# Two more weight units ahead of each expert loop, one of them in the norm's scale buffer

### Which function is being tuned?

```python
for i in range(DEPTH):                      # DEPTH = 2
    y = mla_mixer(x, ...) if i % 2 == 0 else mlstm_mixer(x, ...)
    x = layer_norm(DN_ALPHA * x + y, ln_g[i, 0], ln_b[i, 0])
    y = grouped_moe(x, router_w, router_b, w_gate[i], w_up[i], w_down[i])
    x = layer_norm(DN_ALPHA * x + y, ln_g[i, 1], ln_b[i, 1])

def grouped_moe(x, ...):                    # gate is zero but for the 2 experts of each token
    for e in range(N_EXPERTS):              # 16 experts, 1024 -> 512 -> 1024
        h = jax.nn.silu(x @ w_gate[e]) * (x @ w_up[e])
        y = y + gate[..., e:e + 1] * (h @ w_down[e])
```

### What does the change do?

SyncE loads units 16 and 17 ahead of the loop as well: unit 16 to 2048 floats of `arena` that lie just under the four ring slots, unit 17 to `ln_gb`, once the norm that read it is done. The ring then takes up at unit 18, in slot 0. The norm's scale and shift are loaded after the last expert unit and no longer before the loop. TensorE's first loop turn is written out ahead of the loop, since it alone reads the two extra places; the loop runs the rest. The ring's last units lie two slots on, and the mLSTM loads wait for two more used units each. ScalarE's `first_part(0)` moves from the start of its part of the norm to the place just before `first_part(1)`.

```diff
@@ -64,6 +64,7 @@
 RING = 12
 PAIR_UNITS = 12
 MOE_RING = 16
+ONCE = 2
 PAIRS_PER_TURN = math.lcm(PAIR_UNITS, MOE_RING) // PAIR_UNITS
 UNIT = 2048
 
@@ -268,7 +269,8 @@
             scT = h[:, 0:S]
             hT = v(FC, 2 * SLOTS)
             ye_half = v(FF)
-            assert v.at <= arena_floats - (MOE_RING - RING) * UNIT, v.at
+            once_at = arena_floats - (MOE_RING - RING + 1) * UNIT
+            assert v.at <= once_at, v.at
 
         class M:
             v = Carve()
@@ -381,6 +383,10 @@
             hi = INNER_HI[i % 3] if i < 2 * IC else OUT_HI[(i - 2 * IC) % 6]
             return ring[:, at:at + D], hi, w_lo[:, at:at + D]
 
+        def once(n):
+
+            return arena[:, E.once_at:E.once_at + UNIT] if n == 0 else ln_gb[:, :, :].rearrange("p a d -> p (a d)")
+
         def slot(u):
             if u < RING:
                 return ring[:, u * UNIT:(u + 1) * UNIT]
@@ -429,23 +435,32 @@
                 for n in order:
                     first_free(n)
                     load(slot(n), a["moe"][layer, n // PAIR_UNITS, n % PAIR_UNITS], LANDED[layer].format(n))
-                next_ln(2 * layer + 1)
+                sp.wait_ge(sem("ln_done"), LN_STEPS * (2 * layer + 1))
+                for i in range(ONCE):
+                    n = MOE_RING + i
+                    load(once(i), a["moe"][layer, n // PAIR_UNITS, n % PAIR_UNITS], f"once{i}_landed")
                 sp.wait_ge(sem(f"moe{layer}_rounds"), 1)
                 extra = extra_pairs(sp, layer)
+                first_refill = MOE_RING + ONCE
+                for at in range(MOE_RING):
+                    n = first_refill + at
+                    sp.wait_ge(sem(f"moe{layer}_used"), at + 1)
+                    load(slot(at), a["moe"][layer, n // PAIR_UNITS, n % PAIR_UNITS], LANDED[layer].format(at))
 
                 def refill(first_pair, units):
                     for j in range(units):
-                        n = MOE_RING + j
-
-                        sp.wait_ge(sem(f"moe{layer}_used"), first_pair * PAIR_UNITS + (j + 1))
+                        n = first_refill + MOE_RING + j
+
+                        sp.wait_ge(sem(f"moe{layer}_used"), first_pair * PAIR_UNITS + (n - MOE_RING + 1))
                         pair = (first_pair + n // PAIR_UNITS) % PAIRS
-                        sp.dma_start(slot(n % MOE_RING), a["moe"][layer, bass.ds(pair, 1), n % PAIR_UNITS]
-                                     .rearrange("a p n -> (a p) n")).then_inc(sem(LANDED[layer].format(n % MOE_RING)), 16)
+                        sp.dma_start(slot(j % MOE_RING), a["moe"][layer, bass.ds(pair, 1), n % PAIR_UNITS]
+                                     .rearrange("a p n -> (a p) n")).then_inc(sem(LANDED[layer].format(j % MOE_RING)), 16)
 
                 turn_units = PAIRS_PER_TURN * PAIR_UNITS
                 with sp.Fori(0, extra + (PAIRS - PAIRS_PER_TURN), PAIRS_PER_TURN) as first_pair:
                     refill(first_pair, turn_units)
-                refill(extra + (PAIRS - PAIRS_PER_TURN), turn_units - MOE_RING)
+                refill(extra + (PAIRS - PAIRS_PER_TURN), turn_units - first_refill - MOE_RING)
+                next_ln(2 * layer + 1)
                 return extra
 
             def mla_region_free(u):
@@ -478,7 +493,7 @@
 
             for u in range(M_UNITS):
                 if u < M_RING:
-                    sp.wait_ge(sem("moe0_used"), extra * PAIR_UNITS + PAIRS * PAIR_UNITS - MOE_RING + u + 1)
+                    sp.wait_ge(sem("moe0_used"), extra * PAIR_UNITS + (PAIRS * PAIR_UNITS - MOE_RING + ONCE + u + 1))
                 else:
                     mlstm_unit_used(u - M_RING)
                 load(slot(u % M_RING), a["mlstm"][u], LANDED[1].format(u % M_RING))
@@ -758,8 +773,6 @@
 
                 own.did(nc.scalar.activation(act_stats[:, 5:6], eps[:, :], ACT.Sqrt))
                 act.wait_ge(sem(s + "added"), TC)
-                if layer == 0:
-                    first_part(0)
                 ys = [bank[b][:, :] for b in LN.moe[1]]
                 spent = (E.h, E.ye_half)
                 for half in range(2):
@@ -785,6 +798,7 @@
             moe(0)
 
 
+            first_part(0)
             first_part(1)
             turned_x(1, 1)
             first_part(2)
@@ -1592,14 +1606,18 @@
                                   stop=False, skip_group_check=True)
                     return last
 
-                def expert_pair(first, c):
+                def expert_pair(first, c, first_turn):
 
                     g = first + c
 
                     def landed(u):
-                        rounds, at = divmod(c * PAIR_UNITS + u, MOE_RING)
+                        n = c * PAIR_UNITS + u
+                        if first_turn and MOE_RING <= n < MOE_RING + ONCE:
+                            pe.wait_ge(sem(f"once{n - MOE_RING}_landed"), 16 * (layer + 1))
+                            return once(n - MOE_RING)
+                        rounds, at = divmod(n if first_turn and n < MOE_RING else n - ONCE, MOE_RING)
                         pe.wait_ge(sem(LANDED[layer].format(at)),
-                                   first * PAIR_UNITS + 16 * (rounds + 1) + landed_before(layer, at))
+                                   first * PAIR_UNITS + (16 * (rounds + 1) + landed_before(layer, at)))
                         return slot(at)
 
 
@@ -1655,9 +1673,11 @@
                         add_half(t, 0)
                     pe.wait_ge(sem(s + "ye_half"), g + 1)
 
-                with pe.Fori(0, extra + PAIRS, PAIRS_PER_TURN) as first:
+                for c in range(PAIRS_PER_TURN):
+                    expert_pair(0, c, True)
+                with pe.Fori(PAIRS_PER_TURN, extra + PAIRS, PAIRS_PER_TURN) as first:
                     for c in range(PAIRS_PER_TURN):
-                        expert_pair(first, c)
+                        expert_pair(first, c, False)
                 pe.wait_ge(sem(s + "ye1"), extra + (PAIRS + 1))
                 for t in range(TC):
                     add_half(t, 1).then_inc(sem(s + "added"), 1)
```

### Where does the old version spend its time?

The page is one execution under the profiler, slowest core; times in us unless marked ns, Lnnn a source line. Parts: engine busy times, 40 slices in busy tenths (PEclk is TensorE's granted clock), DMA queues, the critical chain, the costliest instruction groups (busy, mean ns, idle before and its releaser), DMA issues.

```text
span 780.8 us, 10331 instructions
## 1 busy us (share of the span) xinstructions
PE 741.2 (95%) x3884; PEld 431.9 (55%) x3884; DVE 314.2 (40%) x651; ACT 193.4 (25%) x343; POOL 59.8 (8%) x111
## 2 busy tenths in 40 slices
PE   6999999999999999899999999979999999999984
PEld 2767454444344434379998997767544344434431
DVE  1526163212121112169886678866421122112215
ACT  0324021111011001066554665341210011001103
POOL 2040020000000000042221000001100000000000
PEclk9999999999999999999999999989999999999998
DMA  8956554999999999995332433059699999999992
GB/s 327 415 216 279 210 220 170 422 421 422 420 421 421 422 421 422 421 423 213 147 110 89 170 121 108 0 214 386 264 414 420 423 421 421 421 423 420 422 422 94
DMA packets 35591, 245.86 MB, mean 315 GB/s; under 512 B 4320, under 2 KB 5088, under 8 KB 7008
## 3 DMA queue, kind: packets, MB, share of 16 engines
q1 hardware_dynamic: 35552, 245.36, 77.2%
HBM read 244.29 MB, written 1.05 MB: 314 GB/s over the span
## 4 chain that ended last, share of the span: by engine, by line
PE 76%; DMA 8%; DVE 7%; SPq 4%; ACT 3%; issue 2%; DVEq 0%; ACTq 0%
PE bank L1618 23%; PE bank L1649 12%; DMA ring<-in_moe 7%; PE bank L1575 4%; SPq L442 4%; PE bank L1591 4%; PE bank L1448 4%; PE bank L1677 3%; PE bank L1679 3%; PE bank L1678 3%; PE bank L1436 2%; PE bank L1816 2%; PE bank L1392 2%; PE bank L1817 2%; PE bank L1818 2%
## 5 line engine op out<-in xcount | busy, mean ns | idle before, releaser
L1165 DVE TENSOR_TENSOR arena<-arena,bank 128x512 f32<-128x512 f32 x16 | 11.0, 689 | 221.1 <-ACT arena L744 221.1
L1618 PE MATMUL bank<-ring,x_tok 128*64 128x512 f32 x384 | 86.1, 596 | 4.3 <-DMA ring<-in_moe 4.3
L1649 PE MATMUL bank<-ring,arena 128*64 128x512 f32 x384 | 85.0, 595 | 0.0
L1618 PE MATMUL bank<-ring,xT 128*64 128x512 f32 x384 | 84.0, 593 | 0.7 <-issue 0.7
L1679 PE MATMUL bank<-xT_r,w_lo 128*128 128x256 f32 x248 | 69.9, 282 | 0.0
L744 ACT ACTIVATE arena<-bank 128x512 f32<-128x512 f32 x16 | 9.6, 599 | 228.9 <-PE bank L1618 228.9
L1618 PEld LDWEIGHTS bank<-ring,x_tok 128*64 128x64 f32 x384 | 26.4, 137 | 60.0 <-issue 49.9
L1618 PEld LDWEIGHTS bank<-ring,xT 128*64 128x64 f32 x384 | 27.5, 137 | 54.1 <-issue 53.8
L1649 PEld LDWEIGHTS bank<-ring,arena 128*64 128x64 f32 x384 | 26.5, 137 | 49.6 <-issue 48.0
L1677 PE MATMUL bank<-xT_r,w_hi 128*128 128x256 f32 x168 | 49.0, 292 | 0.0
L1678 PE MATMUL bank<-w_hi 128*128 128x256 f32 x168 | 47.5, 283 | 0.0
(11 more groups left out here) (307 smaller groups left out, 1246.4 us busy)
## 6 DMA issues: line engine op xcount, KB each, us to landing
ring<-in_moe SPq DMA_DIRECT2D x144, 1024.0 KB, 17.7
arena<-in_moe SPq DMA_DIRECT2D x48, 1024.0 KB, 20.8
ring<-in_mlstm SPq DMA_DIRECT2D x24, 1024.0 KB, 5.4
ring<-in_mla_o SPq DMA_DIRECT2D x1, 4096.0 KB, 24.7
ln_gb<-in_ln SPq DMA_DIRECT2D x4, 1024.0 KB, 13.4
ring<-in_mla_ukv SPq DMA_DIRECT2D x1, 2048.0 KB, 15.5
ring<-in_mla_in SPq DMA_DIRECT2D x3, 576.0 KB, 8.0
ring<-in_mla_uq SPq DMA_DIRECT2D x1, 1536.0 KB, 11.3
```

The costliest lines, as they stand in the source:

```text
L1618: last = mm(bank[4 + m][side[e], :], xg[:, k, side[e]], w[:, m, e], start=(k == 0), stop=(k == DC - 1), skip_group_check=True)
L1649: last = mm(bank[5 - half][side[e], :], E.hT[:, f, side[e]], w[:, ff, e], start=(f == 0), stop=(f == FC - 1), skip_group_check=True)
```

### How long did it take before?

| | |
|---|---|
| time, median of 3 runs | 783.13 us |
| the profiled execution's own time | 782.89 us |
| its span | 780.8 us |
| TensorE (PE) busy | 741.2 us, 95% |
| VectorE (DVE), ScalarE (ACT), GpSimd (POOL) busy | 40%, 25%, 8% |
| share of the 16 DMA engines, hardware queue | 77.2% |
| mean granted clock of TensorE | 0.992 |
| loads of expert units: count, KB each | 144 to `ring`, 48 to `arena`, 1024 |

### Did it help?

Run time stayed within half a per cent, down by 0.42%.

The changed kernel takes 779.67 us (median of 6 runs, 779.14 to 780.48), against 782.89 us before (median of 6 runs). The ratio is 0.9958, with a 95% interval of 0.9942 to 0.9974: faster by 3.2 us, where 5.1 us had been forecast. The profiled execution took 780.48 us, with a span of 778.4 us and a mean granted clock of 0.987 (0.992 before). So the profile shows the slow end of the measured times, 0.8 us over the median. Its clock is also the lowest of the six; the other five executions had 0.989 or 0.990.

A forecast was written before the change was run, and what follows sets the result against it. The prediction took DMA, not TensorE, to set the pace in both expert loops. From 783.1 us it took 6.3 us of stalls and added 1.2 us for the moved split: 778.0 us, range 776.2 to 780.2.

The forecast's parts named there:

- DMA falls behind TensorE in the loops, and two units of lead remove both stalls: Both expert loops: 12 units take 30 us against TensorE's 25.75; stalls of 3.0 and 3.3 us go, saving 6.3 us.
- The norm's load behind the last unit costs nothing: Norm after the expert loop: its load lands at 328, before its reader at about 334, so no cost.
- The written-out turn makes TensorE wait for its instructions: Expert loops, strongest way to the other side: instruction fetches through full DMA queues stall 4 us per layer, giving 786 us.
- The move of the first split, from the start of ScalarE's part of layer 0's last norm to behind it, costs 1.2 us: Layer 0, before the first convolution: cast at 342.45 instead of 336.38; charged 1.2 us, between nothing and 2 us.
- The splits on GpSimd end about 2 us later: GpSimd, layer 0: three splits of 2.4 us or more run back to back, holding up the memset and first convolution.

### Why was the prediction right about the loops and short on the price of the move?

**The main cause.** The kernel became 3.2 us faster (ratio 0.9958), the difference of two effects. The last pair of each expert loop no longer waits for its weights, which gives 6.9 us in the traces. The mLSTM behind the first loop gives over half of that back, 4.2 us in the profiled execution (the slowest of the six), in three parts. The moved split delays the first score matmul by a net 1.2 us. TensorE's idle wait there grows from 0.5 to 2.4 us, and its clock falls to half behind it, which costs 1.5 us. A second fall of the clock, 57 us on, costs 1.6 us where it occurs; it is not shown to come from the change.

**DMA falls behind TensorE in the loops, and two units of lead remove both stalls: right.** TensorE repeats a pair every 25.75 us while 12 units need 30 us of transfer at 420 GB/s. The prediction put this as DMA setting the pace of the loops. It set the time of the last pair only: the seven pairs ahead of it run at TensorE's 25.75 us in both kernels, apart from the gap between the two loop turns. The forecast took 3.0 and 3.3 us out. The loops shortened by 3.3 and 3.6 us; the extra 0.3 us in each is the gap between the two loop turns, which was 0.34 and 0.37 us and is 0.04 and 0.02 us now that the first turn is written out. With one unit of lead instead of two, 0.2 and 0.7 us of stall were left; the arithmetic of 2.5 us a unit had given 0.5 and 0.8. With only the norm's load moved and no extra unit, stalls of 4.2 and 3.2 us stood.

**The norm's load behind the last unit costs nothing: right.** VectorE's first instruction that reads the scale (line 926) starts at 334.55 in layer 0, 0.04 us behind the statistics that it also needs, so no wait for the load is seen there.

**The written-out turn makes TensorE wait for its instructions: did not happen.** This was the strongest way to a slower kernel, with 4 us a layer. The pairs of the first turn run at the same 25.75 us, though the instruction queue brings 31 packets over the whole execution and not 23. No row had stood behind the 4 us.

**The move of the first split, from the start of ScalarE's part of layer 0's last norm to behind it, costs 1.2 us: this term failed.** The direct delay is what had been charged: 1.94 us more on the way to the first score matmul, less 0.77 us that the stretch of the norm gains, where ScalarE no longer casts weights first, 1.17 us in sum. That the two agree so closely is partly luck: the charge was a guess between 0 and 2 us of delay, and the gain in the norm was not in it. What the sum left out is TensorE's clock. With the split put back, the changed kernel takes 775.92 us (ratio 0.9912) and not 779.67 us (0.9958): the move costs 0.46%, or 3.6 us, three times the charge. From the intervals of the two ratios I estimate 1.7 to 5.5 us for it. Moved alone in the kernel before, it costs 0.40% (0.26 to 0.55), or 2.0 to 4.3 us, and TensorE's wait of 2.3 us and the half clock behind it appear there too. With the wait of the changed kernel filled by matmuls that nothing reads, the score matmul comes no earlier, but the clock stays at 1.00 and the 57 us behind it shrink from 58.36 to 56.88 us. The forecast of 778.0 us fell 1.7 us short of the measured 779.67 us. It would have fallen shorter still had the loops not given 0.6 us more than was counted, which was luck too.

By the Trainium skill, "TensorE: Matmul & The Clock Gate", section "What's actually happening", activity releases the throttle, and TensorE has two levels of clock, 2.4 GHz busy and 1.2 GHz idle. The traces agree at this wait: 1.00 ahead of it, 0.50 in the stretch behind it, and 1.00 behind it when it was filled.

**The splits on GpSimd end about 2 us later: right in kind.** All three now run back to back. Measured from the end of the loop, VectorE's memset behind the third split comes 17.1 us on, against 15.7 us before, so 1.4 us later where 2 had been said. A split takes GpSimd 2.4 us and VectorE 1.22 us (line 1217). The Trainium skill, "GPSIMD Engine Reference", section "4.1 Engine selection", puts two-input elementwise work at about twice VectorE's time on GpSimd, and these two rows agree. The three take 7.48 us back to back and stand in the chain of waits of the changed kernel; in the kernel before, with the first one apart from the others, none of them does.

**What stays open.** The second fall of the clock can't be put down to the move alone. The wait of 1.9 us ahead of it is in all seven profiled kernels, and the clock fell behind it in four: the changed kernel, the one with the split moved alone, the one with only the norm's load moved, and the one with the split put back and a single extra unit. In the kernel before, the one with the split put back and two units, and the one with the wait filled it stayed at 1.00. Each fall cost about 1.6 us. In the one with the wait filled the clock fell instead 31 us further on, behind no wait of more than 0.5 us, and cost 1.5 us there. So a part of the 3.6 us between the two forms of the changed kernel may be this second fall and not the move; the two traces themselves differ by 1.2 + 1.5 us from the move and 1.6 us from it. What decides whether it falls was not tried.

The mean clocks of the timed executions say that the move lowers the clock in general, and also that falls come and go within one kernel. The kernel before had 0.989 to 0.994 in 20 executions and the one with the split put back 0.992 to 0.994 in six. With the split moved, the changed kernel had 0.987 to 0.990 in six and the kernel before 0.989 or 0.990 in nine. With the wait filled as well, the changed kernel had 0.989 to 0.992 in six. In the kernel before, executions at 0.994 took 781.2 to 783.7 us and those at 0.989 or 0.990 took 783.9 to 785.4 us. So a profile of one execution does not say what falls belong to a kernel, and a fall counts as its own only where the timed clocks bear it out.

### What carries over to other kernels?

Where a ring of buffers is drained faster than DMA fills it, and the head start covers all but the last turns, the stall comes at the end of the loop. Its size divided by the transfer time of one buffer says how many more units have to be loaded ahead; buffers that are idle only at the start of the loop are enough for that. When a small piece of work is moved off one engine's path, follow it to TensorE: a wait that grows from 0.5 to 2.4 us cost 1.2 us as a delay and 1.5 us more as a halved clock behind it. Such a wait can be filled with matmuls that nobody reads, but the 1.2 us of delay stay. It is cheaper to keep the early piece in the gap where the engine was idle anyway: 775.92 against 777.80 us, though the intervals of the two ratios just overlap.

### What did the runs show of the hardware that had not been expected?

TensorE's granted clock fell to half behind an idle stretch of only 2.3 to 2.4 us in both kernels that had one unfilled, and behind one of 1.9 us in four of seven. It stayed at 1.00 where the first of these waits was only 0.5 us, in the five others. It also fell once, in the kernel with the filled wait, with no idle stretch of more than 0.5 us ahead of it. Executions of one and the same kernel differed in their mean clock, 0.989 to 0.994 in 20 of the kernel before. The cost of one fall was steady: 58.36 and 58.38 us against 56.87 or 56.88 us for the first, and 17.71 to 17.75 us against 16.15 or 16.16 us for the second.
